# A hybrid decoder layer on eight cores: two residual inputs of the output projection loaded during the state space, and loads ahead of stores in SyncE's order

### Which function is being tuned?

```python
h = rms_norm(x, mix_pre_g[l])
proj = h @ w_mix_in[l]
q, k, v, u = jnp.split(proj, [ATTN_WIDTH, 2 * ATTN_WIDTH, 3 * ATTN_WIDTH], axis=-1)
attn = dilated_attention(q, k, v).astype(x.dtype)
ssm = s5_mixer(u, a_re[l], a_im[l], log_dt[l], b_re[l], b_im[l], c_re[l], c_im[l],
               d_skip[l], w_glu[l], b_glu[l]).astype(x.dtype)
mixed = jnp.concatenate([attn, ssm], axis=-1) @ w_mix_out[l]
x = x + rms_norm(mixed, mix_post_g[l])
h = rms_norm(x, ffn2_pre_g[l])
x = x + 0.5 * rms_norm(swiglu(h, ffn2_w_in[l], ffn2_w_out[l]), ffn2_post_g[l])
```

### What does the change do?

Two new x buffers (`P["xb"]`, 16 KB per partition each) are placed in memory that the state space uses until its third of four passes is done. SyncE loads x of tiles 0 and 1 into them from within the state space's order, behind `get_y(2)` and ahead of the last pass's `put_y` stores. The projection's own two x buffers then begin with tiles 2 and 3 and go on in turn. In the projection's loop the load of `cin` runs one tile further ahead: that of tile ti+1 now stands before the store of tile ti-2.

```diff
                                 get_y(0)
                                 get_y(1)
                                 get_y(2)
+
+                                e.wait_ge(pe_h, 2 * NST * 3)
+                                e.wait_ge(pe_y, 24)
+                                for ti in range(2):
+                                    e.dma_start(out=P["xb"][ti][:], in_=dview(x1T, 0, 8, ti * T, T)).then_inc(P["s_x"][ti], 16)
                         get_y(3)
...
-                xb = [S("opx%d" % i, [128, 8, T], F32) for i in range(2)]
+
+                xb = P["xb"] + [S("opx%d" % i, [128, 8, T], F32) for i in range(2)]
+
+                def xtile(ti):
+                    return xb[ti] if ti < 2 else xb[2 + ti % 2]
...
-                s_x = [sem("op_x%d" % b) for b in range(2)]
+                s_x = P["s_x"]
...
-                    e.tensor_tensor(out=y, in0=y, in1=xb[ti % 2][:, c, :], op=ALU.add).then_inc(dve_a, 1)
+                    e.tensor_tensor(out=y, in0=y, in1=xtile(ti)[:, c, :], op=ALU.add).then_inc(dve_a, 1)
...
                     def load_x(ti):
-                        if ti >= 2:
+                        if ti >= 4:
                             e.wait_ge(dve_a, 8 * (ti - 1))
-                        e.dma_start(out=xb[ti % 2][:], in_=dview(x1T, 0, 8, ti * T, T)).then_inc(s_x[ti % 2], 16)
+                        e.dma_start(out=xtile(ti)[:], in_=dview(x1T, 0, 8, ti * T, T)).then_inc(s_x[ti % 2], 16)
...
                     load_c(1)
-                    load_x(0)
-                    load_x(1)
+                    load_x(2)
+                    load_x(3)
+                    load_c(2)
                     for ti in range(2, NT_OWN):
-                        load_c(ti)
+                        if ti + 1 < NT_OWN:
+                            load_c(ti + 1)
                         if ti == 5:
 
                             e.wait_ge(s_st[0], 16 * nst(0, 3))
                             e.dma_start(out=xe[:, :, 0:T], in_=dview(x2T, 0, 8, 0, T)).then_inc(F2["s_x"], 16)
                         store(ti - 2)
-                        load_x(ti)
+                        if ti >= 4:
+                            load_x(ti)
...
-                 s_w=[sem("op_w%d" % b) for b in range(4)], s_c=sem("op_c0"))
+                 s_w=[sem("op_w%d" % b) for b in range(4)], s_c=sem("op_c0"),
+                 s_x=[sem("op_x%d" % b) for b in range(2)])
+        S = place(MIX)
+        P["xb"] = [S("opxe%d" % i, [128, 8, T], F32) for i in range(2)]
```

### Where does the old version spend its time?

One profiled execution on the slowest core, in us unless ns is written; L12 is line 12 of the kernel. 1 busy time (PEld: TensorE's weight loads), 2 busy tenths in 40 slices (PEclk: granted clock), 3 DMA queues, 4 the chain that ended last, 5 costly groups with the idle time before them and its releaser, 6 DMA issues. The chain is left out here.

```text
span 4017.9 us, 53394 instructions; the slowest of 8 cores (3990.2 to 4017.9 us)
## 1 busy us (share of the span) xinstructions
PE 3688.9 (92%) x18479; PEld 1755.3 (44%) x18479; DVE 1858.6 (46%) x2578; ACT 1419.1 (35%) x2240; POOL 201.7 (5%) x132
## 2 busy tenths in 40 slices
PE   4999999999999999999599979967787999999997
PEld 1444444444444444444244456734233444444443
DVE  2344444445444444452656356745565333333332
ACT  1333333333333333332134456734442222223331
POOL 1000000000000000000100001054000000000001
PEclk8999999999999999999799989977888999999998
DMA  9521221211222222116356589777499521222211
GB/s 154 82 53 32 53 52 44 53 47 38 53 53 74 73 65 74 50 35 134 114 170 207 164 203 223 200 177 183 147 271 197 114 63 43 63 63 63 63 19 45
DMA packets 283793, 402.94 MB, mean 100 GB/s; under 512 B 54856, under 2 KB 181704, under 8 KB 279432
## 3 DMA queue, kind: packets, MB, share of 16 engines
q1 hardware_dynamic: 222144, 307.44, 25.9%
q0 software_dynamic: 61392, 92.10, 14.1%
HBM read 303.37 MB, written 137.63 MB: 110 GB/s over the span
## 5 line engine op out<-in xcount | busy, mean ns | idle before, releaser
L298 PE MATMUL f1pG<-f1hT,f1win 128*128 128x512 bf16 x2816 | 668.6, 380 | 32.7 <-DMA f1win<-ffn_w_in 31.9
L305 PE MATMUL f1pU<-f1hT,f1win 128*128 128x512 bf16 x2816 | 667.1, 380 | 0.0
L322 PE MATMUL f1pY<-f1act,f1wout 128*128 128x512 bf16 x2816 | 616.1, 380 | 6.2 <-ACT f1aq L333 5.1
L477 DVE TENSOR_TENSOR f1act<-f1sg,f1pU 128x512 bf16<-128x512 bf16 x352 | 241.5, 686 | 697.3 <-PE f1pU L305 542.2
L380 ACT ACTIVATE f1sg<-f1pG 128x512 bf16<-128x512 f32 x352 | 209.7, 596 | 670.4 <-PE f1pG L298 666.8
L298 PEld LDWEIGHTS f1pG<-f1hT,f1win 128*128 128x128 bf16 x2816 | 275.8, 98 | 368.4 <-issue 39.6
L322 PEld LDWEIGHTS f1pY<-f1act,f1wout 128*128 128x128 bf16 x2816 | 276.2, 98 | 341.0 <-issue 11.2
L305 PEld LDWEIGHTS f1pU<-f1hT,f1win 128*128 128x128 bf16 x2816 | 276.2, 98 | 334.3 <-issue 3.7
L477 DVE TENSOR_TENSOR f2act<-f2sg,f2pU 128x512 bf16<-128x512 bf16 x176 | 120.8, 686 | 452.3 <-PE f2pU L305 392.8
L322 PE MATMUL f2pY<-f2act,f2wout 128*128 128x512 bf16 x1408 | 306.3, 379 | 0.0
L305 PE MATMUL f2pU<-f2hT,f2win 128*128 128x512 bf16 x1232 | 291.0, 379 | 0.0
(11 more groups left out here) (211 smaller groups left out, 3894.7 us busy)
## 6 DMA issues: line engine op xcount, KB each, us to landing
f1xa<-xT SPq DMA_DIRECT2D x16, 2048.0 KB, 9.8
f1ysb<-xT POOLq DMA_DIRECT2D x15, 2048.0 KB, 16.2
qk<-ipsta SPq DMA_DIRECT2D x160, 128.0 KB, 2.0
h2T<-f1h2c SPq DMA_DIRECT2D x128, 128.0 KB, 1.7
iph<-h2T SPq DMA_DIRECT2D x16, 1024.0 KB, 6.7
opx<-x1T SPq DMA_DIRECT2D x8, 2048.0 KB, 14.5
x2T<-opysb SPq DMA_DIRECT2D x16, 1024.0 KB, 7.8
x1T<-f1ysb SPq DMA_DIRECT2D x7, 2048.0 KB, 6.6
```

Of the source, the lines that this page charges most:

```text
L298: ins = e.matmul(pG[m % 2][:], lhsT=win[:, c, f * 128:(f + 1) * 128], rhs=hrow(i, c), start=(c == 0), stop=(c == 7))
L305: ins = e.matmul(pU[m % 2][:], lhsT=win[:, c, DFF + f * 128:DFF + (f + 1) * 128], rhs=hrow(i, c), start=(c == 0), stop=(c == 7))
L322: ins = e.matmul(pY[m % 2][:], lhsT=wout[:, f, j * 128:(j + 1) * 128], rhs=act(f), start=(f == 0), stop=(f == NF - 1))
L477: e.tensor_tensor(out=act(f), in0=sg[m % 2][:], in1=pU[m % 2][:], op=ALU.mult).then_inc(dve_m, 1)
```

### What were the times without the change?

| what | value |
|---|---|
| median of 3 runs | 4016.02 us (4014.05 to 4018.82) |
| the profiled execution's own time | 4019.43 us |
| its span on the slowest core | 4017.9 us (cores 3990.2 to 4017.9 us) |
| PE / DVE / ACT / POOL busy | 92% / 46% / 35% / 5% of the span |
| queue of hardware DMA (SyncE's) | 307.44 MB, 25.9% of 16 engines |
| queue of software DMA (GpSimd's) | 92.10 MB, 14.1% of 16 engines |

### What happened to the run time?

The edit hardly moved the run time (-0.30%).

The changed kernel took 4006.96 us against 4016.02 us in the times of before. Measured side by side, the ratio is 0.9970 (95% interval 0.9956 to 0.9984), about 12 us less; a second comparison on another occasion gave 0.9968 (0.9946 to 0.9991). The forecast was 3999 us, 17 us less. Ratios here leave out executions in which one half of the chip ran at a lower clock.

What follows compares the result with a forecast made beforehand. The prediction took TensorE in the projection to be held by its input: 24 us of stops and slow starts, less 3 us of stops left and 4 us added in the state space, gave 17 us gained, 3999 us, between 3989 and 4011.

Steps and rivals of the forecast that it cites:

- held by its input: Projection: TensorE waits 28.0 us for `cin`, 9.1 us of that ahead of the first tile, which stays.
- 18.9 us of stops: Projection: TensorE's waits for `cin` between tiles, 18.9 us in all.
- 5 us of slow starts: Projection: after each of four stops the first eight products take some 1.2 us more, about 5 us.
- all but 3 us: Projection: 3 us of stops were expected to remain out of the 24 us.
- The x loads ahead of the state space's last stores: State space's end: 4 MB at 330 GB/s take 12 us, stores queue behind; estimated 4 us on the path into the gating.
- The last x was taken to land in 13.40 us as before: Projection's end: last x lands 13.40 us after issue, then the second feed-forward's weights start; all 24 us on the end's path.
- The 4 MB taken out of the projection: Projection: 4 MB leave the 29 MB stretch; the 25 MB that stay take about 86 us at 290 GB/s.
- The sum of 17 us: Whole kernel: 24 - 3 - 4 = 17 us gained, 3999 us.

### Why the gain was 12 us, not 17

The time fell because of the new place of the input's load in SyncE's order. With that reordering alone, and x loaded as before, the kernel took 0.9972 of the time before (0.9959 to 0.9986), 11 us less; the whole change took 0.9970 (0.9956 to 0.9984), 12 us less. With the early x alone it took 1.0026 (0.9994 to 1.0058). The forecast was 3999 us, 17 us less: what it missed are 8 us lost at the end of the state space, for which it had 4, and 5 to 7 us lost while the last x lands, for which it had nothing.

- *TensorE was said to be held by its input, 18.9 us of stops and 5 us of slow starts, of which all but 3 us would go.* Right, mechanism and size, on the mean of the cores. From the projection's first product to the issue of the last x the cores took 143.2 us on the mean before and 122.4 after: 20.8 us for the 21 forecast. TensorE now waits once for its input, before the first tile. The order carries most of it: with it alone that stretch took 126.6 us, with the early x alone 134.7 us.
- *The x loads ahead of the state space's last stores were put at 4 us on the path.* Mis-sized. They cost 8 us: from the first of these stores to the last reading back of what they store took 13.9 us before and 22.3 after. The first 128 KB store landed 15.31 us after its issue, the last one, with the 4 MB through, after 2.79 us; the fifth gating (VectorE's multiplication that fills a store's buffer) waited 9.61 us for the first of four buffers. The prediction named the queue and the four buffers, but did not follow the first store to its landing: 4 MB at its own 330 GB/s are 12 us. The second x load landed at 2819.72 us, and the first store, issued at 2805.08 us, right behind it at 2820.39 us. With the x loads behind the last reading back, the stretch took 14.4 us. The Trainium skill, page "DMA: Bandwidth & Descriptors", section "Queues, rings and completion order", says that on each DMA engine the descriptors of one issuer are consumed in the order of their ring; this trace agrees, 15.31 us for the store behind 4 MB against 2.79 us without.
- *The last x was taken to land in 13.40 us as before, so that its earlier issue would reach the end whole.* This step failed. From its issue to the start of the next weights the cores took 13.3 us before, 20.3 and 17.9 in two traces after. SyncE issues sooner than the transfers drain, and the last x stands behind them: with 3 MB of earlier x left out on every core the step took 13.2 us. How much of it is the core's own traffic and how much that of its partner was not separated: in the first trace the step took 22.3 to 23.8 us on the core of each pair that was ahead, 16.7 to 18.4 us on the one behind; in the second these ranges overlap. With the new order and x as before it took 18.1 us; with the early x and the old order, 13.4. So the order itself gives back about 5 us here, of the 16.6 us that it wins before.
- *The 4 MB taken out of the projection.* They did what was said there: with the old order the projection's stretch falls from 143 to 134.7 us, with the new order from 126.6 to 122.4. The place they were moved to took 8 us for it. As built, this half of the change paid nothing that the time shows.
- *The sum of 17 us.* 20.8 - 8.4 - 7.1 us and small differences leave 4.6 us in the first traces, and 7.7 us on the mean of two traces of each kernel (246.3 to 238.6 us from the last pass's first store to the next stage's first product). All executions of one occasion agree with the traces: the mean of the eight cores' spans fell by 6.4 us, from 3999.6 to 3993.2 us, less than half of the forecast. The slowest core, which is what is timed, fell by 11.7 us, because it lay 15.0 us above the mean of the cores before (13.7 us without one execution of 4043.22 us) and 9.7 us with the change. No step of the prediction speaks of the cores coming closer together, and its cause stays open. So about half of the 12 us is what the prediction's steps came to, and that the time came as near to 3999 us as it did is partly luck.
- *The early x in a better place.* With the x loads moved behind the last reading back the traces show some 7 us less than with the change (231.5 against 240.4 and 236.8 us); the time shows 3 us (ratio 0.9962, interval 0.9948 to 0.9976), which the intervals do not tell from nothing. The mean of the cores does tell: 3987.8 us over four executions, against 3993.3 us over eight with the order alone on the same occasion, in ranges that do not meet (3986.7 to 3989.3 and 3992.3 to 3994.9 us). So the 4 MB taken out of the projection are worth some 5.5 us to the mean core where no store has to wait for them.

### What carries over to other kernels?

When one engine issues all transfers, ask of each load which waits stand ahead of it in that order; moving a load whose buffer is long free ahead of a store that waits for computation removed all of TensorE's stops for its input between tiles here. Moving bytes to a quieter stage paid here only behind the small transfers that this stage's own path waits for: 4 MB put ahead of 128 KB stores cost 8 us, the same 4 MB a few instructions later nothing that could be seen in that stretch. After such a change, look for the transfer that the next stage waits for: issued sooner, the last x took 5 to 7 us longer to land, behind what was still under way. When the metric is the slowest of several cores, read their mean as well: it scattered less, and showed a gain of 6.4 us where the slowest core showed 11.7.

### What did the runs show of the hardware that was not expected?

Issuing a transfer holds SyncE itself when much is under way. On core 7 of the kernel with early x alone, the single issue of a 1 MB input at 2991.24 us took 7.39 us. About 6 MB issued before it had not landed in full: two halves of a result tile, an x and the tile read back. One at 2918.59 us, when nothing of the projection had been stored yet and the x loads before it had landed (by 2913.83 us), took 0.36 us:

```profile
2918.59 0.36 SPq L1588 DMA_DIRECT2D opc<-catT  x1
...
2991.24 7.39 SPq L1588 DMA_DIRECT2D opc<-catT  x1
```

So transfers under way can delay everything behind them in SyncE's order, and not only the data.
